# Retention's gate by the exponential, and the order of work behind feed-forward

### What is the reference?

```python
# each of the two layers
x = layer_norm(DEEPNORM_ALPHA * x + mix, ln1_g[i], ln1_b[i])
x = layer_norm(DEEPNORM_ALPHA * x + swiglu(x, ffn_w1[i], ffn_w3[i], ffn_w2[i]), ln2_g[i], ln2_b[i])
x = x + jax.nn.sigmoid(x @ ple_w_gate[i] + ple_b_gate[i]) * (p[i] @ ple_w_proj[i])
...
# retention, per head of 128 columns; g is 256 x 512
y = (y - mu) * lax.rsqrt(var + NORM_EPS)
y = jax.nn.silu(g.astype(f32)) * y
...
# adaLN vector of the third block
mod = jax.nn.silu(c) @ w_ada[l] + b_ada[l]
```

### What does the change do?

Retention's gate `silu(g)` was two ScalarE Silu operations, in step 13. Now it is `g / (1 + exp(-g))`: ScalarE computes the exponential and adds one, VectorE takes the reciprocal and multiplies; the first half does so in step 12. In the last but one step of the second feed-forward product (`late`), the low split of the piece ahead and the adaLN step are left out; the split goes to GpSimd behind the second token tile's statistics, the adaLN step to the end of the norm. The first products behind a norm wait for the first tile's high part, and only the product that uses the low part waits for that. Two or six filler matmuls are added behind the embedding product, and one load of gain rows becomes two later ones.

```diff
-    def step(products, low=V, hold=False, meantime=None):
+    def step(products, low=V, hold=False, meantime=None, late=False):
...
         if held["from"] is None:
-            split_low(q + AHEAD, low=low)
-            ada_step()
+            if late:
+                held["late"] = q + AHEAD
+            else:
+                split_low(q + AHEAD, low=low)
+                ada_step()
...
-    def mm3(o, left, right, start, stop):
+    def mm3(o, left, right, start, stop, low=None):
         T.matmul(o, left[0], right[0], start=start, stop=False, skip_group_check=True)
         T.matmul(o, left[0], right[1], start=False, stop=False, skip_group_check=True)
+        if low:
+            pe.wait(low)
         return T.matmul(o, left[1], right[0], start=False, stop=stop, skip_group_check=True)
...
-                h = dve.did(V.tensor_copy(xh[:, 0, :], tmp[:, 0, :]))
+                h = operand["first_high"] = dve.did(V.tensor_copy(xh[:, 0, :], tmp[:, 0, :]))
...
                     q = held["from"] + lows.index(i)
+                    if held["late"] is not None:
+                        V.wait_ge(s_low, held["late"] + 1)
+                        held["late"] = None
                     split_low(q + AHEAD)
...
         r1 = token_scale(st, 1, s1)
+        if held["late"] is not None:
+            split_low(held["late"], low=G)
         V.wait_ge(*r1)
...
-            later["rows01"] = load_rows(0, 2, xd)
+            G.wait_ge(*xd)
+            later["rows0"] = load_rows(0, 1, (s_used, q0 + 20))
+            later["rows1"] = load_rows(1, 2, (s_used, q0 + 30))
...
-        y = project((hh, hl), KF, sums[2:4], need=gated_in, hold=True, by_token=True, behind=behind)
+        y = project((hh, hl), KF, sums[2:4], need=gated_in, hold=True, by_token=True, behind=behind, late=True)
...
             product["ple"] = ple_product(0, p_in)
+            keep_running(bank[3], 6 if layer else 2)
...
+    def gate_denominator(c, src, ready):
+
+        C.wait_ge(*ready)
+        act.wait(copied.get(("silu", c - 1)))
+        e = act.did(C.activation(rg_den[:, :, :], src, ACT.Exp, scale=-1.0))
+        C.wait_ge(*e)
+        copied["den", c] = act.did(C.activation(rg_den[:, :, :], rg_den[:, :, :], ACT.Identity, bias=1.0))
+
+    def gate_silu(c, src):
+
+        V.wait_ge(*copied["den", c])
+        m = dve.did(V.reciprocal(rg_den[:, :, :], rg_den[:, :, :]))
+        V.wait_ge(*m)
+        copied["silu", c] = dve.did(V.tensor_tensor(rg[:, :, c * QC:(c + 1) * QC], src, rg_den[:, :, :], ALU.mult))
...
         elif st == 12:
             pe.wait(copied["rg0"])
             quarter(bank[7], (xh, xl), 0, need_x)
+            gate_denominator(0, rg[:, :, 0:QC], copied["rg0"])
             ret_stats(1)
+            gate_silu(0, rg[:, :, 0:QC])
         elif st == 13:
             product["rg1"] = quarter(bank[7], (xh, xl), 4, need_x)
-            copied_out("rg1", rg, 1, ACT.Silu, bank[7], product["rg1"])
-            first_gate = rg[:, :, 0:QC]
-            copied["rg0"] = act.did(C.activation(first_gate, first_gate, ACT.Silu))
+            gate_denominator(1, by_token(bank[7]), product["rg1"])
         elif st == 14:
             ret_gate(0)
+            gate_silu(1, by_token(bank[7]))
             ret_gate(1)
...
         elif st < 19:
-            out_piece(st - 16, 0, copied["rg1"] if st == 16 else None)
+            out_piece(st - 16, 0, copied["silu", 1] if st == 16 else None)
```

More of the change, by code:

```diff
@@ L225, in piece_ops @@
         products(wh[q % AHEAD], wl[q % AHEAD]).then_inc(s_used, 1)
-    held = {"from": None}
-    def step(products, low=V, hold=False, meantime=None):
+    held = {"from": None, "late": None}
+    def step(products, low=V, hold=False, meantime=None, late=False):
         q = pos["q"]
@@ L249, in issued, with held_over @@
         return [(o.sem, o.n) for o in lanes if o.n] + [used_to_now()]
-    def held_over():
-        n = len(held_pieces())
+    def held_over(late=0):
+        n = len(held_pieces()) + late
         held["from"] = None
@@ L268, in need_x @@
         if k == 0 and operand["first"]:
-            pe.wait(operand["first"])
+            pe.wait(operand["first_high"], operand["first"])
         elif operand["ready"]:
@@ L273, in build, with two_k @@
     first_token = {}
-    def two_k(dst, j, nk, left, need, hold=False, by_token=False, meantime=None):
+    def two_k(dst, j, nk, left, need, hold=False, by_token=False, meantime=None, late=False):
         def products(h, l):
@@ L280, in products @@
                 t, kk = (a_, b_) if by_token else (b_, a_)
-                need(ks[kk])
+                low = None
+                if left[0] is xh and ks[kk] == 0 and operand["first"]:
+                    pe.wait(operand["first_high"])
+                    low = operand["first"]
+                else:
+                    need(ks[kk])
                 if pos["q"] < AHEAD and (t, kk) == (0, 1):
@@ L284, in products @@
                 k, ts, cs = ks[kk], slice(t * P, (t + 1) * P), slice(kk * HALF, (kk + 1) * HALF)
-                last = mm3(dst[t], (left[0][:, k, ts], left[1][:, k, ts]), (h[:, cs], l[:, cs]), k == 0, k == nk - 1)
+                last = mm3(dst[t], (left[0][:, k, ts], left[1][:, k, ts]), (h[:, cs], l[:, cs]), k == 0, k == nk - 1, low)
                 if by_token and t == 0 and kk == 1:
@@ L288, in products, with project @@
             return last
-        return step(products, hold=hold, meantime=meantime)
+        return step(products, hold=hold, meantime=meantime, late=late)
     def no_need(k):
         pass
-    def project(left, nk, dst, width=HALF, need=no_need, hold=False, by_token=False, behind={}, hold_from=None):
+    def project(left, nk, dst, width=HALF, need=no_need, hold=False, by_token=False, behind={}, hold_from=None, late=False):
         if width == HALF:
@@ L299, in project @@
                 done = two_k(dst, j, nk, left, need_x if left[0] is xh else need,
-                             hold and 2 * j + 2 == nk or hold_from is not None and j >= hold_from, by_token and 2 * j + 2 == nk)
+                             hold and 2 * j + 2 == nk or hold_from is not None and j >= hold_from, by_token and 2 * j + 2 == nk, late=late and 2 * j + 4 == nk)
                 if j in behind:
@@ L372, in split_banks @@
         highs = []
+        late = 0 if held["late"] is None else 1
         for j in range(len(banks) + 1):
@@ L411, in split_banks @@
                         split_high(q + 1 + AHEAD)
-        held_over()
+        held_over(late)
     def rsqrt(dst, src, eps_added):
@@ L1181, in products_side_by_side @@
             T.wait_ge(s_low, q0 + 2)
-            for k in range(KD):
+            pe.wait(operand["first_high"])
+            for piece in range(2):
+                g = bank[3 * piece][:, 0:S]
+                for part in (wh, wl):
+                    T.matmul(g, part[(q0 + piece) % AHEAD][:, 0:P], xh[:, 0, :], start=part is wh, stop=False,
+                             skip_group_check=True)
+            need_x(0)
+            for piece in range(2):
+                T.matmul(bank[3 * piece][:, S:2 * S], wh[(q0 + piece) % AHEAD][:, 0:P], xl[:, 0, :], start=False, stop=False,
+                         skip_group_check=True)
+            for k in range(1, KD):
                 need_x(k)
@@ L1414, in norm1 @@
         def norm1(first, y, src, layer=layer, st=st):
-            dve.wait(later["rows" if layer == 0 else "rows01"])
+            if layer == 0:
+                dve.wait(later["rows"])
+            else:
+                dve.wait(later["rows0"], later["rows1"])
             if layer == 0:
@@ L1510, in build @@
     rg = sb(inner, "rg", [P, NT, HALF])
+    rg_den = sb(inner, "rg_den", [P, NT, QC])
     rmix = sb(inner, "ret_mix", [P, NT, HALF])
@@ L1931, in ret_gate @@
         gs = slice(c * QC, (c + 1) * QC)
-        V.wait_ge(*copied[f"rg{c}"])
+        V.wait_ge(*copied["silu", c])
         V.wait_ge(*copied["norm", c])
@@ L2222, in feature_pair @@
         T.wait_ge(s_low, q + 2)
-        for k in range(KD):
+        pe.wait(operand["first_high"])
+        for i in range(2):
+            for part in (wh, wl):
+                T.matmul(dst[i], part[(q + i) % AHEAD][:, 0:P], xh[:, 0, :], start=part is wh, stop=False, skip_group_check=True)
+        need_x(0)
+        for i in range(2):
+            T.matmul(dst[i], wh[(q + i) % AHEAD][:, 0:P], xl[:, 0, :], start=False, stop=False, skip_group_check=True)
+        for k in range(1, KD):
             need_x(k)
```

### Where does the old version spend its time?

How to read it: one execution, slowest core, us unless ns; L and a number is a source line. 1 busy time by engine, 2 the same in 40 slices (tenths; PEclk the granted TensorE clock), 3 DMA queues, 4 the chain that set the end, 5 groups by cost and what they waited for, 6 DMA issues and landing times.

```text
span 1736.7 us, 30124 instructions
## 1 busy us (share of the span) xinstructions
PE 1696.4 (98%) x10188; PEld 1502.5 (87%) x10188; DVE 1290.4 (74%) x2544; ACT 968.7 (56%) x1782; POOL 209.1 (12%) x156
## 2 busy tenths in 40 slices
PE   9999999999999998999899999999999999999998
PEld 8878888799988887898899999999998888888886
DVE  5468876877788778867667784888997676666666
ACT  5745554466555544557444547888884444333333
POOL 2100000012100000122106785000000000000000
PEclk9999999999999999999999999999999999999999
DMA  7534757656547686444225555444445555555554
GB/s 241 187 124 150 269 191 266 222 172 214 198 138 267 206 289 243 150 146 158 95 88 194 171 181 171 146 140 142 145 146 185 191 191 184 193 193 193 193 193 145
DMA packets 86354, 317.49 MB, mean 183 GB/s; under 512 B 9632, under 2 KB 9904, under 8 KB 85488
## 3 DMA queue, kind: packets, MB, share of 16 engines
q1 hardware_dynamic: 77328, 279.48, 48.6%
q10 hardware_dynamic: 7200, 25.45, 3.9%
q0 software_dynamic: 1728, 11.25, 1.8%
HBM read 315.08 MB, written 1.05 MB: 182 GB/s over the span
## 4 chain that ended last, share of the span: by engine, by line
PE 69%; DVE 5%; DMA 2%; ACT 2%; issue 1%; POOL 0%; SPq 0%; ACTq 0%; DVEq 0%; POOLq 0%
PE bank L260 13%; PE bank L262 13%; PE bank L261 13%; PE bank L2185 10%; PE bank L2189 5%; PE bank L1167 5%; PE bank L2415 3%; PE bank L1171 2%; DVE wl L199 2%; DMA ring<-in_stream 2%; ACT wh L192 1%; PE bank L541 1%; PE bank L355 1%; DMA ada<-in_w_ada 1%; PE bank L595 1%
## 5 line engine op out<-in xcount | busy, mean ns | idle before, releaser
L192 ACT ACTIVATE wh<-ring 128x1024 fp32r<-128x1024 f32 x526 | 555.4, 1058 | 556.6 <-PE bank L262 351.1
L199 DVE TENSOR_TENSOR wl<-ring,wh 128x1024 fp32r<-128x1024 f32 x476 | 583.2, 1228 | 293.3 <-ACT wh L192 292.1
L260 PE MATMUL bank<-wh,xs 128*128 128x512 f32 (+1 forms) x796 | 286.0, 359 | 4.6 <-DVE wl L199 2.4
L261 PE MATMUL bank<-wl,xs 128*128 128x512 f32 (+1 forms) x796 | 281.5, 354 | 0.0
L262 PE MATMUL bank<-wh,xs 128*128 128x512 f32 (+1 forms) x796 | 281.5, 354 | 0.0
L2185 PE MATMUL bank<-xs,wh 128*128 128x512 f32 x736 | 250.8, 402 | 0.0
L1167 PE MATMUL bank<-xs,wh 128*128 128x512 f32 x704 | 223.0, 396 | 3.7 <-DVE xs L383 2.3
L260 PE MATMUL bank<-xs,wh 128*128 128x256 f32 x632 | 182.0, 288 | 1.8 <-DVE xs L383 0.9
L262 PE MATMUL bank<-xs,wl 128*128 128x256 f32 x632 | 178.8, 283 | 0.0
L261 PE MATMUL bank<-xs,wh 128*128 128x256 f32 x632 | 178.7, 283 | 0.0
L260 PEld LDWEIGHTS bank<-wh,xs 128*128 128x128 f32 x796 | 151.1, 190 | 29.1 <-DVE wl L199 5.0
(11 more groups left out here) (484 smaller groups left out, 2767.0 us busy)
## 6 DMA issues: line engine op xcount, KB each, us to landing
ring<-in_stream SPq DMA_DIRECT2D x529, 512.0 KB, 3.3
ada<-in_w_ada ACTq DMA_DIRECT2D x48, 512.0 KB, 4.6
rows<-in_rows POOLq DMA_DIRECT2D x1, 2560.0 KB, 11.4
rows<-in_rows POOLq DMA_DIRECT2D x2, 1024.0 KB, 5.6
con<-in_early POOLq DMA_DIRECT2D x1, 1374.0 KB, 14.4
x_feature_major<-in_x_fm SPq DMA_DIRECT2D x4, 256.0 KB, 5.9
x<-in_x_tm POOLq DMA_DIRECT2D x1, 1024.0 KB, 5.8
weighted<-in_subkeys POOLq DMA_DIRECT2D x1, 1024.0 KB, 5.2
```

The source lines that it names most:

```text
L192: C.activation(wh[q % AHEAD][:, :], ring[slot][:, :], ACT.Copy).then_inc(s_high, 1)
L199: low.tensor_tensor(wl[q % AHEAD][:, :], ring[slot][:, :], wh[q % AHEAD][:, :], ALU.subtract).then_inc(s_low, 1)
L260: T.matmul(o, left[0], right[0], start=start, stop=False, skip_group_check=True)
L261: T.matmul(o, left[0], right[1], start=False, stop=False, skip_group_check=True)
```

### What were the times without the change?

| what | before |
|---|---|
| time, median of 3 (lowest to highest) | 1737.52 us (1736.2 to 1744.49) |
| the profiled execution, its span | 1738.08 us, 1736.7 us |
| TensorE busy (matmul) | 1696.4 us, 98% |
| VectorE, ScalarE, GpSimd busy | 1290.4, 968.7, 209.1 us |
| granted clock, 660 to 700 us (norm behind the second feed-forward) | 0.96 |
| granted clock, 850 to 910 us (end of the softmax stream, output projection) | 0.94 |
| TensorE's waits for the first tile's low part (L383), five in all | 4.4 us |
| TensorE's waits for ScalarE's normed rows (L454), two in all | 4.9 us |
| 16 transposes L363 at 685.70; 16 at 720.21 | 3.52 us; 1.78 us |

### What did the forecast say?

TensorE is busy 98% of the span, so only its gaps can move; VectorE bounds the gate. Terms 7 - 5 - 2 give 0, plus a little for a cold start: 1738.5 us, 8 in 10 between 1731 and 1746.

### Faster or slower?

Change in run time: +0.44%.

| what | before | after |
|---|---|---|
| time, median (lowest to highest, 4 runs each) | 1736.86 us (1735.2 to 1744.49) | 1746.57 us (1745.34 to 1747.94) |
| the profiled execution, its span | 1738.08 us, 1736.7 us | 1747.34 us, 1746.0 us |
| TensorE, VectorE, ScalarE busy | 1696.4, 1290.4, 968.7 us | 1703.0, 1299.9, 968.7 us |
| granted clock, 325 to 345 us (norm of the first layer) | 1.00 | 0.91 |

The kernel became slower: the ratio after to before is 1.0044, with a 95% interval of 1.0029 to 1.0059, which is 5 to 10 us (the two medians of the table alone give 1.0056, which lies inside it). The spans of the two profiles differ by 9.3 us.

What follows compares the result with a forecast made beforehand.

Steps and rivals of the forecast that it cites:

- The gate's term: Retention's gate, where VectorE sets the end: two 3.3 us reciprocals and 0.7 us products, less 1.0 us idle, plus 7 us.
- The "little" for a cold start: Behind the gate: a little time, given no number, added for TensorE starting cold after the longer gap.
- The table loads beside the path: Gate stretch: ScalarE's Silu and table loads lie beside VectorE's unbroken run, so taking them away buys nothing by itself.
- the term of the norms: Norms behind feed-forward: split to GpSimd, adaLN product later, fillers keep the clock; minus 5 us in both layers together.
- The term of the first operand: First products behind a norm: high parts no longer wait for the low subtraction (0.43 us); about minus 2 us.
- The rival named in the forecast: Gate: long reciprocal costs 0.6 us, gate adds under 2 us, norms and operands keep 7 us; about 1731 us; no chance given.

### Why was the prediction right about the class and short by 8 us?

The measured time lies 8.1 us over the forecast of 1738.5 us and 0.6 us over its range; the likeliest class, within 0.5%, held (ratio 1.0044). That it held is luck: the interval, 1.0029 to 1.0059, reaches over the bound, and two of the three terms of the sum brought next to nothing of what was forecast. Below, the delay of a stretch is how much later TensorE is done with its weight pieces than in the kernel before, at the stretch's end less at its start.

**The main cause.** The change made the kernel slower by 5 to 10 us because VectorE computes two reciprocals of 128x512 (3.34 us each) in its own queue, in a stretch in which its queue sets when TensorE can go on. With the Silu put back alone and everything else of the change kept, the kernel took 1739.35 us beside 1739.9 us before it (ratio 0.9991); with the gate's change alone on the kernel before, 1749.3 us beside 1739.31 us (ratio 1.0056); with the two reciprocals replaced by a maximum of 0.68 us each in the same places, 1740.34 us (ratio 1.0008 instead of 1.0044).

**The gate's term was right.** It was forecast as two times 3.3 us for a reciprocal and 0.7 us for a product, 8 us, less 1.0 us of idle time of VectorE: plus 7 us. Measured were 3.34 and 0.69 us, 8.1 us together, and 8.0 us of delay in the stretch. Of the idle time 0.24 us was left after. The length came from two short reciprocals of the profile before: 166 ns for 2 columns and 253 ns for 16 make 6.2 ns a column, and 166 + 510 x 6.2 = 3328 ns, from 16 columns at most to 512, was within 0.5%. The "little" for a cold start was 1.35 us: from the second group of retention statistics on VectorE to the first matmul of the output projection it was 859.21 to 873.03 us, 13.8 us, and then 860.42 to 880.92 us, 20.5 us, 6.7 us more; the remainder of the 8.0 us lies behind that matmul, where matmuls started 0.21 instead of 0.12 us apart until 884 us.

**The table loads beside the path: right.** It was said that taking ScalarE's two table loads away buys nothing, since VectorE runs without a break beside them. With the exponential in the place of Silu, and so without the loads, the stretch was 0.3 us shorter, although the chain of waits before had both loads (1.28 us each) on it.

**The step that failed is the term of the norms**, "the split moves to GpSimd, the product later, and fillers keep the clock: minus 5 us". Measured were +0.7 us in the first layer and -0.2 us in the second; in three further profiles with the same norms (the gate put back alone, the exponential in the place of Silu, the maximum in the place of the reciprocals) +0.7 us and -1.9 to -2.1 us. The overlap was missed: an operation moved to GpSimd was taken to be off VectorE's path. GpSimd's split of 2.34 us starts 0.07 us ahead of VectorE's norm of the second token tile, and holds it off: 3.02 us instead of 1.00 us for the pair, in both layers. With the split made to wait for the norm, the pair took 1.00 us again, and the split held off the next cast instead (1.52 us for 0.29 us).

Those 2.0 us used up what the change had won ahead of them. In the second layer the residual sum started 2.3 us sooner against the pieces (680.72 instead of 681.57 us, with the pieces 1.4 us late), and -0.2 us was left. It could not start sooner still, since an adaLN product ahead of it in VectorE's queue waited for its load. In the three further profiles that load landed sooner: the sum started 3.8 to 4.1 us sooner, and about -2 us was left.

The clock did not set the delay of the first layer. There TensorE stood for 1.4 us between the transposes, and its granted clock, 1.00 before, fell to a half for 3.4 us, fillers or not; later TensorE waited less for VectorE's next low split (0.5 instead of 1.4 us). With the gate put back the clock stayed at 1.00, and the delay was 0.7 us all the same. In the second layer it fell for 3.4 us before and after alike, and not in the three further profiles; what that was worth is not shown by itself.

**The term of the first operand was too large.** Minus 2 us was forecast for products that no longer wait for the low subtraction. Of 4.4 us of waits for the first tile's low part, 2.6 us remain as waits for its high part, and 0.6 us came up as waits for low parts made later. Around the norms behind the mixers the pieces are done no sooner (0.0 us): the wait that follows there, for a later tile, was 0.7 us before and after, so TensorE, once started, catches up with the tiles that VectorE still has to make.

**The sum.** Forecast were 7 - 5 - 2 and a little, 1738.5 us; the traces say 8.0 + 0.5 + 0, and 0.6 to 0.7 us outside these stretches, 0.5 us of it ahead of the first. The rival named in the forecast, a reciprocal of 0.6 us and 1731 us (1732 us by its own terms), fell with the 3.34 us. With short operations in its place the kernel took 1740.34 us, not 1731 us: the gate still cost 2.2 us, and in that profile the norms gave 1.2 us in both layers together (+0.7 and -1.9 us).

### What carries over to other kernels?

Price a reciprocal on VectorE by two short ones in the profile, and its place by whether VectorE's queue is without idle time there; an engine that is 74% busy overall can be the limit of a stretch. A table load on the chain of waits can be worth far less than its length, here 0.3 of 2.56 us, where another engine's queue ends as late: put a function of the resident table in its place, and time that. An operation that moves to GpSimd isn't off VectorE's path if it starts just ahead of casts or tensor-scalar operations there: look at which VectorE operations lie beside it, and at what they read.

### What did the runs show of the hardware that was not expected?

The same wait does not always cost the same clock. Around 787 us, TensorE waits 2.7 to 2.8 us for GpSimd's rotated keys in all seven profiles. In that of the kernel with the Silu put back, the granted clock was at a half from 787.6 to 797.8 us and the pieces behind it came 4.3 us later; with the exponential in the place of Silu it was the same, and with the gate alone it fell for 6.8 us. In the other four, the kernel before and the kernel after among them, it stayed at full speed there. Executions of one kernel on one chip lay between 1735.21 and 1742.73 us, so that a difference of 2 us between two kernels can't be read from a single profile of each. The steps by stretch are firmer where the stretch repeats: the gate's was 8.0 and 7.9 us in two kernels and the first norm's 0.7 us in four, but the second norm's lay between -2.1 and -0.2 us in four profiles with the same operations.
